# Adding the split rows of the adaLN modulation by a product with a two-column selector in place of four transposes and a reduction

## What was changed

In `late_columns` and `mod1_columns` each of the four transposes of a 128 x 128 block, which write 128 columns of PSUM, becomes a matmul with the same block as one operand and the first two columns of `pick` as the other; it writes two columns of PSUM, already summed over the four partial rows. In `late_taken` and `mod1_taken` the reduction over the four partial rows is gone, and the addition of the bias reads PSUM instead of the reduced values. The 20 pieces, their places and their semaphores stay.

```diff
             def late_columns(q):
                 ...
                 for t in range(4):
-                    last = nc.tensor.transpose(psum[:, 5, t * P:(t + 1) * P], late_row[:, t * P:(t + 1) * P], ident)
+                    last = mm(psum[:, 5, 2 * t:2 * t + 2], late_row[:, t * P:(t + 1) * P], cm("pick")[:, 0:2])
                 last.then_inc(S["late_columns"], 1)
             def mod1_columns(q):
                 ...
                 for t in range(4):
-                    last = nc.tensor.transpose(psum[:, 7, t * P:(t + 1) * P], mod_piece[:, t * P:(t + 1) * P], ident)
+                    last = mm(psum[:, 7, 2 * t:2 * t + 2], mod_piece[:, t * P:(t + 1) * P], cm("pick")[:, 0:2])
                 last.then_inc(S["mod_columns"], 1)
-            def four_rows(bank):
-                return psum[:, bank, :].rearrange("p (t c r) -> p t r c", c=4, r=32)[:, :, 0:2, :]
             def late_taken(q):
                 at = 4 * (MOD_FIRST + q)
                 dve.wait_ge(S["late_columns"], q + 1)
-                m = mod[:, 0, at:at + 4]
-                link(V.tensor_reduce(m, four_rows(5), AX_X, ALU.add))
-                own(tt(m, m, bc(cl("mod_b", at, 4), 2, 2), ALU.add).then_inc(S["late_taken"], 1), S["late_taken"])
+                own(tt(mod[:, 0, at:at + 4], psum[:, 5, 0:8].rearrange("p (a b) -> p a b", b=2),
+                       bc(cl("mod_b", at, 4), 2, 2), ALU.add).then_inc(S["late_taken"], 1), S["late_taken"])
             def mod1_taken(q):
                 dve.wait_ge(S["mod_columns"], q + 2)
-                m = mod[:, 1, 4 * q:4 * q + 4]
-                link(V.tensor_reduce(m, four_rows(7), AX_X, ALU.add))
-                own(tt(m, m, bc(cl("mod_b", 48 + 4 * q, 4), 2, 2), ALU.add).then_inc(S["mod_taken"], 1), S["mod_taken"])
+                own(tt(mod[:, 1, 4 * q:4 * q + 4], psum[:, 7, 0:8].rearrange("p (a b) -> p a b", b=2),
+                       bc(cl("mod_b", 48 + 4 * q, 4), 2, 2), ALU.add).then_inc(S["mod_taken"], 1), S["mod_taken"])
```

## What the kernel has to compute

```python
for i in range(DEPTH):
    sh1, sc1, g1, sh2, sc2, g2 = split(silu(c) @ mod_w[i] + mod_b[i], 6)
    ch1, cs1, cg1, ch2, cs2, cg2 = split(silu(c_ctx) @ mod_w[i] + mod_b[i], 6)
    hl = rms_norm(x, norm_mix[i]) * (1.0 + sc1) + sh1
    hc = rms_norm(xc, norm_mix[i]) * (1.0 + cs1) + ch1
    yc, yl = mixer(hc, hl, ...)        # SSD and GLA in layer 0, gated DeltaNet in layer 1
    x = x + g1 * yl
    x = x + g2 * swiglu(rms_norm(x, norm_ffn[i]) * (1.0 + sc2) + sh2, ...)
    ...                                # the same for the context, not in the last layer
return rms_norm(x, final_norm)
```

## Baseline

| | |
|---|---|
| median of 3 runs | 1966.82 us |
| the three runs | 1963.31, 1966.82, 1967.63 us |
| profiled execution, time | 1967.63 us |
| profiled execution, span of the trace | 1965.8 us |
| granted TensorE clock, share of full | 0.992 |
| TensorE matmul busy | 1900.1 us (97%) in 12780 instructions |
| TensorE weight load busy | 1280.3 us (65%) |
| VectorE busy | 882.0 us (45%) in 1782 instructions |
| ScalarE busy | 578.2 us (29%) |
| chain that ended last | TensorE 89%, VectorE 5%, ScalarE 3%, issue 1%, DMA 1% |

### Its profile

One profiled execution on the slowest core, in us unless ns is written; L12 is line 12 of the kernel. 1 busy time (PEld: TensorE's weight loads), 2 busy tenths in 40 slices (PEclk: granted clock), 3 DMA queues, 4 the chain that ended last, 5 costly groups with the idle time before them and its releaser, 6 DMA issues.

```text
span 1965.8 us, 30876 instructions
## 1 busy us (share of the span) xinstructions
PE 1900.1 (97%) x12780; PEld 1280.3 (65%) x12780; DVE 882.0 (45%) x1782; ACT 578.2 (29%) x1332; POOL 102.7 (5%) x102
## 2 busy tenths in 40 slices
PE   6999999999999999999999999999989998999997
PEld 2444677775664458888844474445765666899986
DVE  2541676104780044444200055556858877056601
ACT  4121234513541031111100041224355777022200
POOL 0000231000000000000000000000311111000000
PEclk9999999999999999999999999999989999999999
DMA  7433110233301212222212122112224201334442
GB/s 291 171 144 142 43 43 32 76 130 130 131 2 65 75 65 88 89 92 93 84 63 76 64 108 86 65 64 86 87 88 173 88 2 66 129 129 172 172 154 82
DMA packets 28009, 193.62 MB, mean 98 GB/s; under 512 B 3004, under 2 KB 4285, under 8 KB 5854
## 3 DMA queue, kind: packets, MB, share of 16 engines
q1 hardware_dynamic: 27826, 191.51, 26.8%
q10 hardware_dynamic: 44, 0.14, 0.0%
HBM read 190.59 MB, written 1.05 MB: 97 GB/s over the span
## 4 chain that ended last, share of the span: by engine, by line
PE 89%; DVE 5%; ACT 3%; issue 1%; DMA 1%; POOL 0%; SPq 0%; ACTq 0%; DVEq 0%; POOLq 0%
PE psum L784 88%; DVE ws_sb L2227 2%; DVE gl_tmp_sb L2227 1%; ACT ws_sb L1700 1%; ACT arena_sb L1700 1%; DMA arena_sb<-w 1%; DVE ws_sb L2230 1%; ACT wide_sb L1700 0%; PE psum L1043 0%; PE psum L984 0%; POOL wide_sb L2802 0%; PE psum L1192 0%; ACT const_sb L1700 0%; PE psum L1203 0%; DVE xT_sb L2230 0%
## 5 line engine op out<-in xcount | busy, mean ns | idle before, releaser
L784 PE MATMUL psum<-hT_sb,ring_sb 128*128 128x512 f32 (+3 forms) x1600 | 487.6, 456 | 1.1 <-ACT hT_sb L1700 1.1
L784 PE MATMUL psum<-arena_sb,ring_sb 128*128 128x256 f32 (+2 forms) x1552 | 457.0, 452 | 4.6 <-ACT arena_sb L1700 2.0
L784 PEld LDWEIGHTS psum<-hT_sb,ring_sb 128*128 128x128 f32 (+1 forms) x1600 | 277.3, 189 | 194.3 <-issue 178.4
L784 PEld LDWEIGHTS psum<-arena_sb,ring_sb 128*128 128x128 f32 x1552 | 283.1, 190 | 170.0 <-issue 144.0
L1700 ACT ACTIVATE ws_sb<-psum 128x256 f32<-128x256 f32 (+5 forms) x365 | 162.0, 446 | 634.0 <-PE psum L784 624.1
L784 PE MATMUL psum<-arena_sb,ws_sb 128*128 128x256 f32 (+3 forms) x1536 | 250.7, 317 | 1.7 <-DVE hT_sb L2227 0.9
L784 PE MATMUL psum<-ring_sb,hT_sb 128*128 128x256 f32 (+3 forms) x1248 | 240.8, 372 | 0.7 <-issue 0.6
L784 PEld LDWEIGHTS psum<-ring_sb,hT_sb 128*128 128x128 f32 (+1 forms) x1248 | 194.8, 176 | 53.0 <-issue 22.0
L784 PEld LDWEIGHTS psum<-arena_sb,ws_sb 128*128 128x128 f32 (+1 forms) x1536 | 208.1, 180 | 29.9 <-issue 12.4
L2230 DVE SCALAR_TENSOR_TENSOR xT_sb<-psum,mod_sb,xT_sb 128x256 f32<-128x256 f32 x48 | 23.2, 484 | 384.1 <-PE psum L784 383.5
L1700 ACT ACTIVATE wide_sb<-xT_sb 128x512 f32<-128x512 f32 (+1 forms) x40 | 21.8, 544 | 381.6 <-PE psum L784 295.3
(11 more groups left out here) (190 smaller groups left out, 1663.1 us busy)
## 6 DMA issues: line engine op xcount, KB each, us to landing
ring_sb<-w SPq DMA_DIRECT2D x146, 1024.0 KB, 4.8
hT_sb<-w SPq DMA_DIRECT2D x16, 1024.0 KB, 4.8
arena_sb<-w SPq DMA_DIRECT2D x8, 1024.0 KB, 18.1
ring_sb<-w SPq DMA_DIRECT2D x8, 768.0 KB, 4.0
xT_sb<-x SPq DMA_DIRECT2D x1, 2048.0 KB, 9.5
const_sb<-consts SPq DMA_DIRECT2D x1, 2048.0 KB, 9.3
y<-xT_sb SPq DMA_DIRECT2D x1, 1024.0 KB, 4.8
ring_sb<-w SPq DMA_DIRECT2D x2, 256.0 KB, 3.7
```

What stands on the lines that cost most here:

```text
L784: return nc.tensor.matmul(o, l, r, start=start, stop=stop, **kw)
```

## Forecast, written ahead of the run

TensorE, 97% busy, was taken to bound the kernel where the change acts. Longer pieces, 6.0 us, less 1.5 us given back or hidden in waits, made +4.5 us: 1971.3 us, within 1967.5 to 1974.5 us.

## Timing with the edit

The edit cost 0.61% of the run time.

The changed kernel takes 1976.77 us (median of 6, 1972.68 to 1980.53) against 1966.19 us (median of 6, 1963.31 to 1967.63) for the kernel before: slower by 10.6 us, more than twice what was forecast and outside the range. The ratio is 1.0061, 95% interval 1.0046 to 1.0077; it goes by all 23 executions of the changed kernel on record, whose mean is 1977.7 us. Measured again beside other kernels, it took 1975.0 us against 1965.4 us, ratio 1.0051 (1.0036 to 1.0066).

The account below looks back on a forecast made before the run.

Parts of the forecast that it names:

- The direction: Whole kernel: slower, +4.5 us; chance of slower by over 0.2% put at 0.53.
- records double: TensorE, each piece: a transpose leaves one matmul record, an f32 product two, so eight products stand as 16 records.
- writing fewer columns doesn't make up for it: TensorE, each piece: a record with two columns is no cheaper than one with 128.
- VectorE's saved reduction: VectorE, 20 pieces: loses 0.19 us plus a 0.03 us gap each, 4.4 us in all; TensorE mostly doesn't wait for it.
- The prediction's rival: DeltaNet stage: VectorE paces it, eight pieces cost nothing; +1.8 us remain, 1968.6 us, no change (within 0.2%: chance 0.43).
- the term per piece: TensorE, all 20 pieces: each holds it 0.27 to 0.33 us more, 5.4 to 6.6 us, say 6.0 us.
- the 1.5 us taken off: Taken from the 6.0 us: 0.8 us DeltaNet stage, 0.2 us last piece of layer 0, 0.5 us waits of TensorE.
- these 0.2 us: Last piece of layer 0: VectorE's lost reduction gives back 0.2 us.
- 0.5 us had been taken off: Pieces whose longer product fits into a wait of TensorE: 0.5 us less.
- 0.8 us had been taken off: DeltaNet stage, some of eight pieces: VectorE, on the chain part of the time, gives back 0.8 us.

## Afterwards

### Why the kernel became slower, and by more than the prediction said

**The main cause.** The modulation of both layers is made in pieces, and the change replaced the four transposes in each of 20 pieces by four f32 products. Each f32 product occupies TensorE with two records, each behind its own 128 x 128 weight load. From its first record to the start of the next matmul (its distance, below) a piece therefore mostly takes 0.88 us instead of 0.53 us, in the DeltaNet stage 0.99 instead of 0.59 us, and TensorE is 97% busy. Over the 20 pieces this is 20.04 - 13.20 = +6.8 us in the traces, the larger part of the measured +10.6 us. Two products instead of four, all else of the change kept, brought the kernel to 1964.88 us, 1.6 us below the 1966.47 us of the kernel before beside it (interval 0.2 to 3.7 us); the distances had shrunk by 1.7 us. The Trainium skill, Perfetto Trace Analysis, Transposes, says "Ensure logical transpose operations use transpose, as opposed to a standard matmul". These runs agree: 0.88 us against 0.53 us for four blocks, although the product writes 2 columns and the transpose 128.

**What held.** The direction; that records double; that writing fewer columns doesn't make up for it (four records of two columns hold TensorE for 0.44 us, four transposes for 0.53 us); and that VectorE's saved reduction (0.19 us and a gap in each piece) is worth little. With the reduction alone left out the kernel took 1965.39 us against 1966.47 us, -1.1 us with an interval that holds zero. The prediction's rival, that VectorE paces the DeltaNet stage so that its eight pieces are free, is false: from the first to the last of these pieces the trace has 87.23 us before and 89.63 us after, and with the twelve pieces of layer 1 alone changed the kernel took 1973.23 us, +6.8 us (interval 4.1 to 9.2 us).

**The step that failed first: the term per piece.** It was put at 0.27 to 0.33 us, 6.0 us for 20 pieces, from a distance of 0.107 us per record on one stretch near 35 us. That distance gives 0.86 us for eight records; the pieces took mostly 0.88 us among the projections and 0.99 us in the DeltaNet stage, where the transposes, too, had held 0.59 and not 0.53 us. So the extra was 0.35 and 0.40 us, some 7.5 us for 20 pieces before anything is given back. The prediction had seen the 0.59 us of the late pieces and set the early price of a record against it.

**The second, a smaller one: the 1.5 us taken off.** The traces show about 1.0 us. At the last piece of layer 0 TensorE then waits for VectorE, 1.30 instead of 1.52 us; these 0.2 us came as forecast. At the last piece of layer 1 a wait for ScalarE swallowed the extra of 0.4 us (1.17 to 1.18 us); 0.5 us had been taken off for pieces of this kind. In the DeltaNet stage, where 0.8 us had been taken off for VectorE's shorter step, the time from the first to the last piece grew by 2.40 us and the distances in it by 2.79 us, so 0.4 us came back; with the reduction alone left out that time fell by 0.33 us. The four pieces in the GLA stage went from 2.12 to 3.53 us and gave nothing back. Together that is 7.5 - 1.0 = +6.5 us, and from the first record of the first piece to the end of the span the two first traces differ by 1894.7 - 1888.3 = +6.4 us.

**The third: the granted clock wasn't in the sum.** The prediction had no term for it. Between the two profiled executions, 1967.63 us before and 1974.86 us after, it makes no difference: both have a mean of 0.992, with the lower clock only in other places. They are 7.2 us apart, 0.8 us of it ahead of the first piece. The window 1570 to 1580 us, behind the last piece, in the windows view (busy us of PE, PEld, DVE, ACT, POOL, then the granted clock), first before:

```profile
1570.00:1580.00 10.00, 10.00 (x116) 6.65 (x114) 8.69 (x23) 9.10 (x29) 2.46 (x3) 1.00 0.01 2
```

and after:

```profile
1570.00:1580.00 10.00, 10.00 (x90) 6.37 (x88) 7.17 (x19) 6.46 (x22) 0.00 (x0) 0.83 0.01 2
```

TensorE is busy throughout in both. (The windows don't hold the same work to the instruction, as the kernel after is some 6 us behind by then.) 0.83 means about a third of the window at the lower of the two clocks (1.2 instead of 2.4 GHz). All four traces of kernels with four products per piece in layer 1 have 0.83 or 0.84 there; the four others, with transposes or with two products, have 1.00. But the kernel before has 0.82 from 1594 to 1600 us, where the changed kernel has 1.00, so in these two traces the stretch stands in another place and is not one more.

The executions of one kernel differ, though, and here the changed kernel does worse. Of its 23 executions on record 13 took 1972.6 to 1977.3 us at a granted clock of 0.988 to 0.992, and 10 took 1980.2 to 1982.6 us at 0.986 to 0.989. Of 31 executions of the kernel before, timed beside the experiments, 21 took 1963.7 to 1967.5 us at 0.992 to 0.993, and 10 took 1969.3 to 1970.9 us, nine of these at 0.990. The mean clocks are 0.9896 and 0.9919, the mean times 1977.7 and 1967.2 us. A straight line through the executions of one kernel gives 1.3 (changed) to 1.6 us (before) for 0.001 of clock. By this estimate the lower clock is worth 3 to 4 us of the 10.5 us, and 6.7 to 7.4 us are left, which is what the pieces cost in the traces.

One place where the clock differs can be priced. Between the first record of the last piece of layer 0 and that of the next piece stands the same work in three of the traces. It took 22.42 us in the first trace of the changed kernel, at a clock of 1.00 from 460 to 486 us; 25.77 us in a second trace of it, at 0.80; and 27.15 us in that of the kernel with layer 0 alone changed, at 0.74. So such a stretch costs 3 to 5 us in an execution that has it.

**What stays open.** The clock's part rests on how times and clocks go together in the executions on record, not on a run that changed the clock alone. Why the changed kernel is granted less clock in more of its executions isn't shown. Filling TensorE's wait ahead of the GLA stage left 1974.55 us against 1975.0 us, with 0.992 or 0.993 in all five runs against 0.988 to 0.992 in six, which doesn't decide it. Nor was it tried apart whether a record's time is that of the matmul or that of its weight load.

### What to carry to other kernels

On a TensorE-bound path count matmul records and their weight loads, not columns: with a 128 x 128 f32 block as the stationary operand a product with two columns has twice the records of a transpose and took 1.7 times as long here (0.88 against 0.53 us for four). Folding a small sum into the transposing matmul can pay only where the engine that made the sum is on the critical chain; here that brought back about 0.6 us over 20 pieces, and the fold moved work from an engine 45% busy to one 97% busy. And take the price of a form from the stage where it will stand, comparing like with like: here an early price set against a late one put the extra of a DeltaNet piece at 0.27 us where it was 0.40 us. Last, where a difference is below 1%, look at the granted clock of every execution and not only of the profiled one: the two profiled executions, at the same mean clock, were 7.2 us apart, the medians 10.6 us.

### What the runs showed of the hardware beyond that

- The same eight records (128 x 128 loaded, two columns) take 0.88 us from first record to next matmul in five of the first seven pieces, among the projections, and 0.99 us in seven of the eight pieces of the DeltaNet stage; four of them 0.44 and 0.54 us, four transposes 0.53 and 0.59 us. The clock was at full in both places of the changed kernel; why the second is slower was not tried.
- The granted clock falls to half in stretches of some us at much the same places of the program, but their length varies between executions of one kernel: at the start of the GLA stage, over the same 12 us, 1.00 in one trace of the changed kernel and 0.72 in another. In the second the clock fell at 464.5 us, about 1 us behind the end of a wait of TensorE for VectorE of 1.3 us.
- One kernel's times spread with it: the kernel before took 1963.7 to 1967.5 us in 21 executions at 0.992 to 0.993 and 1969.3 to 1970.9 us in 10, nine of them at 0.990.
